# A decoder step on one core: in tiles of seven products, the next tile's first copy and first corner go ahead of the convolution's taps

### Which function is being tuned?

```python
def _conv_ffn(h, prev, w_gate, w_up, conv_w, conv_b, w_down):
    t = h.shape[1]
    gate_in = h @ w_gate
    buf = jnp.concatenate([prev.astype(gate_in.dtype), gate_in], axis=1)
    conv = conv_b
    for j in range(CONV_W):
        conv = conv + conv_w[j] * buf[:, j:j + t]
    out = (jax.nn.gelu(conv) * (h @ w_up)) @ w_down
    return out, buf[:, -(CONV_W - 1):]
```

### Which lines change?

In the loop over a run's tiles, two calls move. On ScalarE `last_tap` of a tile moves from the end of that tile's iteration into the next tile's iteration, behind its first copy. On VectorE `first_taps` of a tile moves from the end of its iteration into the next tile's, behind its first corner. The first tile's iteration and the loops' ends keep their order. No instruction is added or removed, and nothing is loaded or stored otherwise.

```diff
--- before.py
+++ after.py
@@ -1850,6 +1850,7 @@
                 for t in run:
                     copy_chain(t, 0)
                     if t > run[0]:
+                        last_tap(t - 1)
                         high_seven(t, 3)
                         ff_open(t - 1)
                     if t < run[-1]:
@@ -1861,7 +1862,6 @@
                     if t < run[-1]:
                         high_seven(t + 1, 1)
                         high_seven(t + 1, 2)
-                        last_tap(t)
                     else:
                         high(UNIT[t + 1] + 1)
                 if run[-1] + 2 in SEVEN:
@@ -2560,6 +2560,7 @@
                 for t in run:
                     read_first(t)
                     if t > run[0]:
+                        first_taps(t - 1)
                         low_seven(t, 3)
                     if t < run[-1]:
                         low_seven(t + 1, 0)
@@ -2575,7 +2576,6 @@
                     read_last(t)
                     if t < run[-1]:
                         low_seven(t + 1, 2)
-                        first_taps(t)
             first_taps(FT - 2)
             multiply(FT - 2)
             low_a(0, 4)
```

### Where does the old version spend its time?

One profiled execution on the slowest core, in us unless ns is written; L12 is line 12 of the kernel. 1 busy time (PEld: TensorE's weight loads), 2 busy tenths in 40 slices (PEclk: granted clock), 3 DMA queues, 4 the chain that ended last, 5 costly groups with the idle time before them and its releaser, 6 DMA issues.

```text
span 849.2 us, 17206 instructions
## 1 busy us (share of the span) xinstructions
PE 818.2 (96%) x7342; PEld 772.6 (91%) x7342; DVE 532.1 (63%) x828; ACT 382.1 (45%) x589; POOL 200.8 (24%) x157
## 2 busy tenths in 40 slices
PE   5999999998999999999999999999999999999995
PEld 4989999887989999986599999999999999999995
DVE  6969998899357635112326988888888869310013
ACT  6535414766646324113323745555555558322221
POOL 4100001110550241440025130202020224845430
PEclk9999999999999999999999999999999999999998
DMA  9211212625655395219312223223232332433303
GB/s 336 74 53 51 76 50 100 205 68 170 187 173 153 123 382 189 100 50 391 154 50 79 97 76 100 100 101 100 100 100 100 100 129 96 125 100 100 106 1 101
DMA packets 31294, 104.99 MB, mean 124 GB/s; under 512 B 3930, under 2 KB 7002, under 8 KB 28786
## 3 DMA queue, kind: packets, MB, share of 16 engines
q1 hardware_dynamic: 31218, 103.90, 36.2%
HBM read 96.28 MB, written 6.71 MB: 121 GB/s over the span
## 4 chain that ended last, share of the span: by engine, by line
PE 77%; DVE 12%; ACT 5%; DMA 3%; issue 2%; SPq 1%; DVEq 0%; ACTq 0%
PE pj L696 15%; PE pj L698 15%; PE pj L697 15%; PE aux L703 3%; DMA w_raw<-in 3%; PE aux L705 3%; PE aux L704 3%; PE pj L703 3%; PE pj L705 3%; PE pj L704 3%; PE aux L1245 2%; PE pj L1315 2%; DVE h_lo L1914 2%; PE pj L1022 1%; DVE a_lo L2523 1%
## 5 line engine op out<-in xcount | busy, mean ns | idle before, releaser
L660 POOL TENSOR_TENSOR w_lo<-w_raw,w_hi 128x512 fp32r<-128x512 f32 x106 | 146.1, 1400 | 488.3 <-ACT w_hi L1459 488.1
L696 PE MATMUL pj<-h_hi,w_hi 128*128 128x260 f32 x720 | 206.6, 287 | 11.5 <-POOL w_lo L660 10.0
L698 PE MATMUL pj<-h_hi,w_lo 128*128 128x260 f32 x720 | 203.7, 283 | 0.0
L697 PE MATMUL pj<-h_lo,w_hi 128*128 128x260 f32 x672 | 189.8, 282 | 0.0
L1459 ACT ACTIVATE w_hi<-w_raw 128x1024 fp32r<-128x1024 f32 x78 | 82.5, 1057 | 181.7 <-PE pj L698 148.2
L696 PEld LDWEIGHTS pj<-h_hi,w_hi 128*128 128x128 f32 x720 | 135.9, 189 | 14.3 <-POOL w_lo L660 10.0
L698 PEld LDWEIGHTS pj<-h_hi,w_lo 128*128 128x128 f32 x720 | 135.8, 189 | 0.0
L697 PEld LDWEIGHTS pj<-h_lo,w_hi 128*128 128x128 f32 x672 | 126.8, 189 | 0.2
L660 POOL TENSOR_TENSOR wx_lo<-w_raw,wx_hi 128x512 fp32r<-128x512 f32 x36 | 48.2, 1367 | 102.7 <-ACT wx_hi L1459 102.7
L2590 DVE TENSOR_TENSOR conv<-pj,rinv 128x520 f32<-128x520 f32 x7 | 4.9, 699 | 79.7 <-PE pj L698 79.7
L696 PE MATMUL pj<-h_hi,wx_hi 128*128 128x260 f32 x176 | 49.9, 283 | 0.8 <-DVE h_lo L1914 0.8
(11 more groups left out here) (484 smaller groups left out, 2342.0 us busy)
## 6 DMA issues: line engine op xcount, KB each, us to landing
w_raw<-in SPq DMA_DIRECT2D x126, 512.0 KB, 3.6
caches<-in SPq DMA_DIRECT2D x14, 1024.0 KB, 11.6
vpg<-in SPq DMA_DIRECT2D x16, 256.0 KB, 3.0
kpg<-in SPq DMA_DIRECT2D x12, 256.0 KB, 3.0
x<-in SPq DMA_DIRECT2D x4, 520.0 KB, 7.6
out<-x SPq DMA_DIRECT2D x16, 130.0 KB, 1.9
out<-kT SPq DMA_DIRECT2D x1, 1040.0 KB
far<-in SPq DMA_DIRECT2D x1, 1024.0 KB, 4.7
```

Source lines behind the costliest of these rows:

```text
L660: nc.gpsimd.tensor_tensor(lo[:, part], w_raw[:, raw_of(n) % 4, part], hi[:, part].bitcast(F32), ALU.subtract).then_inc(lo_done, 1)
L696: pe.matmul(out, s_hi, m_hi_, start=first, stop=False)
L697: pe.matmul(out, s_hi, m_lo_, start=False, stop=False)
L698: ins = pe.matmul(out, s_lo, m_hi_, start=False, stop=last)
```

### How long did it take before?

| | |
|---|---|
| median of 3 runs | 853.88 us (853.34 to 854.06) |
| the profiled execution | 851.0 us |
| its span, first to last instruction | 849.2 us |
| mean granted TensorE clock | 0.996 |
| busy time of PE, DVE, ACT, POOL | 818.2, 532.1, 382.1, 200.8 us |
| tiles of seven products in the trace | 14, between 509.26 and 699.36 us |

### What happened to the run time?

Change in run time: +1.3%.

| | before | changed |
|---|---|---|
| median, first timing | 853.61 us (852.10 to 854.06) | 863.31 us (862.98 to 864.04) |
| median, second timing (run e5) | 851.13 us (850.61 to 852.41) | 863.93 us (862.97 to 865.69) |
| ratio, first; second | | 1.0129 (1.0115 to 1.0143); 1.0148 (1.0134 to 1.0162) |
| span of the profiled execution | 849.2 us | 861.2 us |
| tiles 3 to 20, first matmul of tile 3 to first of tile 21 | 190.10 us | 201.77 us |

The account below looks back on a forecast made before the run. TensorE, busy for 96% of the span, was taken as the bound; added waits of 4 x (1.77 + 0.96) + 1.38 = 12.3 us on the 849.2 us span, with the runs' 2.9 us offset, gave 866.2 us, range 862.5 to 869.

Parts of the forecast that it names:

- The prize: Tiles 3 to 20: four last tiles of runs of three take 0.76 us extra each, 3.0 us to win.
- Product 5 at T+7.08: Middle tiles and tile 20: product 5 starts 7.08 us after the tile's first matmul, due at 5.77; stall 1.31.
- Product 7 of middle tiles at T+10.35: Late middle read on VectorE stalls product 7 by 0.32 us; middle tile lasts 11.85 instead of 10.08, +1.77 each.
- Last tiles at 11.80: VectorE arrives late from the middle tile, product 5 at T+7.43; last tiles last 11.80 instead of 10.84, +0.96 each.
- Cover of the rest: Loads and GpSimd's block stay in time: block ready at T+9.8, wanted by TensorE at T+11.8, cover 2 us.
- The last tap moves back by at most a copy: ScalarE: last tap delayed at most 0.4 us, costing nothing since its reader, VectorE's taps, moves back more.
- The rule about the pipe that must be empty: VectorE's next operation waits for an empty pipe: about 0.16 us more per nine stalls, 1.4 us, giving 867.6.
- (a): Middle tiles: taps and corner stay hidden, second copy not really waiting behind the GELU; 857.7 us, chance 0.04.
- (b): Faster: corner delays taps by only 0.35, product 5 pulled in if corner starts by T+1.78; 850.9 us, chance 0.02.
- (c): Nine more pauses drop TensorE's granted clock to 1.2 GHz, adding 10 to 30 us: 876 to 896, chance 0.04.
- (d): No measurable change, within 0.2% (1.7 us), the reordering being absorbed in both tiles; chance 0.02.
- low bound without the middle tiles' second stall: If VectorE is early enough by 0.4, tiles cost 1.38 and last ones 0.61: 9.3 us more, 863.2 us.

Follow-up runs that it names:

- e5: The changed kernel run again with nothing further altered: 863.93 us, ratio 1.0148 to before.
- e4: Before kernel, ScalarE only, third tiles of runs only: last tap behind first copy, second copy ahead of the GELU; 848.12 us, ratio 0.9966.
- e6: Changed kernel with VectorE's taps one step later still, behind the subtraction of block 3: 875.83 us, ratio 1.0291 to before.
- e3: Changed kernel with ScalarE's second copy moved ahead of the GELU in tiles behind the first of a run: 855.93 us, ratio 1.0059 to before.
- e7: Before kernel with both moves in the last tile of each run only, middle tiles in the old order: 855.75 us, ratio 1.0047.
- e1: Before kernel with ScalarE's move alone, last tap behind the next tile's first copy: 860.38 us, ratio 1.0107.
- e9: Before kernel with only the last tap behind the first copy on ScalarE, in third tiles of runs: 851.16 us, ratio 1.0004.

### Why was the prediction right, step by step?

*The prize* of 3.0 us in the stretch: shown by e4, which collects 3.19 there (tiles 9, 13 and 17 lasted 10.86 to 10.88 before, a little more than tile 5's 10.84).

*Product 5 at T+7.08:* measured 7.07 to 7.08 in the four middle tiles and in tile 20. The chain corner, taps, GELU, rounding, second copy was added up from spacings and holds to 0.01 us. That it is this chain is shown from both ends: e6 lengthens it and product 5 follows, e3 cuts the copy out of it and product 5 is on time.

*Product 7 of middle tiles at T+10.35:* measured 10.21, so the tile cost 1.65 and not 1.77. The term too large is the step from corner sums to middle read, taken as 1.25; it is 1.13 here (527.67 to 528.80), since in the kernel before the middle read also had to wait for product 5, whose last matmul ended at 526.68, and it started at 526.72.

*Last tiles at 11.80:* measured 11.76, +0.92 for +0.96. The part that VectorE's lateness plays, corner at +3.44 in place of 3.09, measured +3.41 (534.30 - 530.89), and e7 shows it.

*Cover of the rest:* one sentence was too easy. The stretch made 11.67 us, and 0.45 more were lost behind it, which the prediction had named as a sign of being wrong (lost time outside these tiles): the down projection's wait for the last hidden tiles ends 16.86 us after tile 21's start (710.86), not 16.41 after it (699.36). Its first matmul behind that wait, before and in the changed kernel:

```profile
715.77 0.39 PE L696 MATMUL pj<-a_hi_first,wx_hi 128*128 128x260 f32 x1 [0.39 <-DVE a_lo L2523]
```

```profile
727.72 0.39 PE L696 MATMUL pj<-a_hi_first,wx_hi 128*128 128x260 f32 x1 [0.83 <-DVE a_lo L2523]
```

In the timelines, VectorE's scaling of tile 20's gate (L2518) and GpSimd's subtractions beside it, before:

```profile
698.58 1.16 DVE L2518 TENSOR_TENSOR gate<-gate,rinv 128x520 f32<-128x520 f32 x1
...
696.65 2.52 POOL L660 TENSOR_TENSOR w_lo<-w_raw,w_hi 128x512 fp32r<-128x512 f32 x2 [0.18 <-ACT w_hi L1459]
```

and in the changed kernel:

```profile
710.09 1.61 DVE L2518 TENSOR_TENSOR gate<-gate,rinv 128x520 f32<-128x520 f32 x1
...
706.12 5.03 POOL L660 TENSOR_TENSOR w_lo<-w_raw,w_hi 128x512 fp32r<-128x512 f32 x4 [27.97 <-ACT w_hi L1459]
```

The scaling ends 0.57 us after GpSimd in the first and 0.55 after it in the second (699.74 against 699.17, 711.70 against 711.15); counted from tile 21's start, GpSimd's work ends 0.48 later and the scaling 0.46 later. The scaling heads the chain to the down projection: from its end to that matmul it is 16.02 to 16.05 us in every one of the eleven profiles, wherever the scaling ends. The prediction asked only whether TensorE would miss GpSimd's block, and not whom GpSimd would hold up. That GpSimd is what holds the scaling up is read from timelines and was not tried by itself. The kernels whose tile 20 is that of before and in order (e4, e9) have the wait at 16.43 and 16.44, the others 16.86 to 17.07. The Trainium skill gives the rule in SBUF — State Buffer, SBUF: two separate sides: VectorE and GpSimd share a port pair that one holds for its whole instruction, also against a VectorE operation with two SBUF inputs; by that rule the scaling waits for the end of a subtraction, and the rows agree (its start in the trace, 698.58 or 710.09, then stands ahead of that wait).

*"The last tap moves back by at most a copy"* was wrong as it was put. In middle tiles it moved from T-0.01 to T+1.93, since the copy ahead of it waits for product 1. It cost nothing only because the corner moved the taps still further; alone it costs 7.55 us (e1).

*The rule about the pipe that must be empty* would have made it 1.4 us more; the measured sum is at the rows' value or under it. The prediction quoted the rule without its exception: the same section of the Trainium skill (VectorE: DVE Perf Modes, The DRAIN you can't avoid) says that a next operation that is not held starts earlier. The changed kernel's rows agree with the exception: 522.25 + 0.43 is 0.08 past the next start, 522.60. The same overlap stands in the copy that the prediction put "at exactly the end of the rounding": it starts 0.10 us before that end (535.36 against 534.42 + 1.04).

*The rivals.* (a) fell with the middle tiles' stall; e7, whose middle tiles keep their order, shows what it would have looked like. (b) fell at its stated threshold: the corner is read at T+3.09, not by T+1.78. (c) did not occur in the changed kernel (clock 1.00 in the stretch from 500 to 722 us) but did in e6, at 1.5 us a tile; (d) fell with the total.

*The total:* 12.3 us over the span was forecast, 12.0 measured. The part of the 866.2 us that did not hold is where it starts from: the 853.88 us of the runs shown, 2.9 above the profiled execution. In the three later timings the kernel before has medians of 851.13 to 851.50; with the 12.3 us these give 863.4 to 863.8, and 863.31 and 863.93 were measured. Why it took 853.61 in the first timing, and the difference there was only 9.7 us, no run shows. That the first median fell into the range, 0.8 us from its low end, is therefore in part luck: 9.7 alone would rather have pointed to the low bound without the middle tiles' second stall, and that stall is there. e5 was run to settle this: 12 us within 0.5 was expected if the profile tells all, 9.7 if something outside it gives 2 us back. It gave 12.8, which rules out the second and is 0.3 outside the first.

### What carries over to other kernels?

A wait that is removed is only worth what the next wait on the same path leaves of it: add up the chain to each later consumer before moving anything (here product 3 was on time after the move, product 5 1.3 us or more later than due). On an engine with an order written by hand, moving work behind an operation that must wait for another engine hands that wait to everything behind it; ask what was filling the idle time. And when a copy is late because it stands behind work that waits for someone else, move the copy: in e4, which did so only in the tiles where it was late, that gained 3.1 us (moving it in all tiles, with VectorE's order of before, was not tried).

### What did the runs show of the hardware?

TensorE's clock fell to 1.2 GHz after single waits of 2.2 us between products, behind four products that had followed each other without a wait, in three cases of four (e6), and never after waits of 1.2 to 1.76 us (fourteen, in e6 and the changed kernel); a product of twelve matmuls then took 2.74 us instead of 1.52, and the clock came back within the following one.

VectorE's scaling of 128x520, which reads two tiles in SBUF, took 0.70 us alone and 1.62 to 1.67 us where it started while a subtraction of GpSimd was running, in the last tile of each run of three, before the change and after it. The two operations around it that take one of their inputs from PSUM (L2509, L2517) kept their 0.43 us beside the same subtractions. In e3 it was the other way round: the scaling of tile 5 starts 0.02 us ahead of a subtraction and keeps its 0.70 us, and the subtraction takes 1.83 us instead of 1.26 (5.04 for four before). The changed kernel's scaling in tiles 4 and 5, and the pair in e3:

```profile
532.55 0.70 DVE L2518 TENSOR_TENSOR gate<-gate,rinv 128x520 f32<-128x520 f32 x1
...
541.88 1.67 DVE L2518 TENSOR_TENSOR gate<-gate,rinv 128x520 f32<-128x520 f32 x1
```

```profile
539.98 0.70 DVE L2520 TENSOR_TENSOR gate<-gate,rinv 128x520 f32<-128x520 f32 x1
...
540.00 1.83 POOL L660 TENSOR_TENSOR w_lo<-w_raw,w_hi 128x512 fp32r<-128x512 f32 x1
```
